# Moving the Silus, a block turn and a root within one head of a two-layer streaming encoder

### What does this kernel compute?

```python
u = h @ w_in          # ret q, k, v, z | att q, k, v | merge gates
# retention head: rotary on q and k, then
o = (q k^T * decay) @ v + (q @ S) * cross
y_ret = silu(z) * rmsnorm(o) * gn_g
# attention head: rmsnorm on q and k, then
p = softmax(q k^T * A_DH**-0.5 + bias)
y_att = p @ v
```

### Which lines change?

Three moves within a head; no operation is added or taken away.

- ScalarE: the Silus of tiles 0 and 1 come directly behind the exponential of the sample's scores, ahead of the copy of v of tile 2.
- VectorE: the turn of the older outputs goes from behind `low(5)` to behind the copy of `kaT`.
- GpSimd: the query root goes from behind the rotary to directly behind the key root.

```diff
@@ GpSimd, head
             pool.wait_ge(k_msr, H + 1)
             g.tensor_tensor(k_rs, k_ms, mhalf[:, 0:3], ALU.pow).then_inc(k_pow, 1)
+            pool.wait_ge(q_msr, H + 1)
+            g.tensor_tensor(q_rs, q_ms, mhalf[:, 0:3], ALU.pow).then_inc(q_pow, 1)
             pool.wait_ge(bias_full, H * 96 + 96)
...
             rotary(c)
-            pool.wait_ge(q_msr, H + 1)
-            g.tensor_tensor(q_rs, q_ms, mhalf[:, 0:3], ALU.pow).then_inc(q_pow, 1)
@@ ScalarE, head
             act.wait_ge(pair_done, H * 4 + P0)
-            for t in range(NT):
-                if t == NT - 1:
-                    act.wait_ge(maxs_ready, H + 1)
-                    exponentials(B_C, 2, PAST + P)
+            act.wait_ge(on_ready, H)
+            act.wait_ge(stp_out, H * 16)
+
+            def values(t):
                 acc(c, gr[1][t])
                 c.op(copy(vR[:, t, :], G[gr[1][t][0]][:, 0:DV]))
-            act.wait_ge(on_ready, H)
-            act.wait_ge(stp_out, H * 16)
-            for t, e in enumerate(gr[1]):
-                a.activation(zs[:, t, :], G[e[0]][:, DV:2 * DV], ACT.Silu).then_inc(acc_free[e[0]], 1)
+
+            def gates(t):
+                b = gr[1][t][0]
+                a.activation(zs[:, t, :], G[b][:, DV:2 * DV], ACT.Silu).then_inc(acc_free[b], 1)
+
+            values(0)
+            values(1)
+            act.wait_ge(maxs_ready, H + 1)
+            exponentials(B_C, 2, PAST + P)
+            gates(0)
+            gates(1)
+            values(2)
+            gates(2)
@@ VectorE, head
             low(c, 5)
-            if h >= 2:
-                outputs_turned(c, h - 2, l * HEADS + h - 1)
-
             dve.wait_ge(qss_ready, H * 6 + 6)
...
             v.tensor_copy(kaT[:, :], X[1][:, 0:TOK]).then_inc(ka_ev, 1)
+            if h >= 2:
+                outputs_turned(c, h - 2, l * HEADS + h - 1)
```

### What did one profiled run look like?

How to read it: one execution, slowest core, us unless ns; L and a number is a source line. 1 busy time by engine, 2 the same in 40 slices (tenths; PEclk the granted TensorE clock), 3 DMA queues, 4 the chain that set the end, 5 groups by cost and what they waited for, 6 DMA issues and landing times.

```text
span 1835.3 us, 34842 instructions
## 1 busy us (share of the span) xinstructions
PE 1805.8 (98%) x11810; PEld 1630.1 (89%) x11810; DVE 915.2 (50%) x1390; ACT 767.3 (42%) x1427; POOL 364.8 (20%) x459
## 2 busy tenths in 40 slices
PE   6999999999999999999999999999999999999998
PEld 5877777779999989999988777777899999999998
DVE  3455555556433575543354455555574336655333
ACT  3444444446322344432234444444463224544222
POOL 2243333332000120000023333333300003000000
PEclk9999999999999999999999999999999999999999
DMA  9778888886666634456538778888865665344432
GB/s 351 204 187 214 221 221 222 222 225 197 222 200 208 222 94 125 129 177 200 171 99 217 203 210 224 223 225 223 233 204 179 207 209 203 104 126 126 127 126 103
DMA packets 501004, 347.98 MB, mean 190 GB/s; under 512 B 201822, under 2 KB 459808, under 8 KB 500905
## 3 DMA queue, kind: packets, MB, share of 16 engines
q1 hardware_dynamic: 480784, 292.13, 55.4%
q0 software_dynamic: 12592, 44.99, 7.1%
q10 hardware_dynamic: 7526, 9.58, 1.4%
HBM read 313.56 MB, written 34.37 MB: 190 GB/s over the span
## 4 chain that ended last, share of the span: by engine, by line
PE 88%; issue 7%; DVE 2%; POOL 1%; ACT 1%; ACTq 0%; DMA 0%; POOLq 0%; DVEq 0%
PE G L1471 51%; PE G L1495 25%; PE X L1599 7%; PE X L1431 2%; PE X L1518 2%; DVE hlo L1127 0%; POOL prob L644 0%; DVE hlo L1126 0%; ACT zs L878 0%; DMA crow<-in_c_sample_dram 0%; DVE rstd L1105 0%; DVE hp L1121 0%; PE X L1512 0%; POOL qkR L643 0%; DVE wlo L1037 0%
## 5 line engine op out<-in xcount | busy, mean ns | idle before, releaser
L1037 DVE TENSOR_TENSOR wlo<-raw,whi 128x1024 fp32r<-128x1024 f32 x369 | 460.6, 1248 | 670.1 <-ACT whi L739 669.3
L739 ACT ACTIVATE whi<-raw 128x1024 fp32r<-128x1024 f32 x369 | 390.9, 1059 | 758.6 <-PE G L1471 448.5
L1495 PE MATMUL G<-whi,hhi 128*128 128x512 f32 x832 | 337.8, 406 | 8.1 <-DVE hlo L1127 4.4
L1495 PE MATMUL G<-wlo,hhi 128*128 128x512 f32 x832 | 325.9, 392 | 0.0
L1495 PE MATMUL G<-whi,hlo 128*128 128x512 f32 x832 | 325.5, 391 | 0.0
L1471 PE MATMUL G<-hhi,whi 128*128 128x384 f32 x768 | 259.2, 338 | 2.6 <-DVE hlo L1127 2.6
L1471 PE MATMUL G<-hhi,wlo 128*128 128x384 f32 x768 | 256.9, 334 | 0.0
L1471 PE MATMUL G<-hlo,whi 128*128 128x384 f32 x768 | 256.8, 334 | 0.0
L1495 PEld LDWEIGHTS G<-whi,hhi 128*128 128x128 f32 x832 | 156.6, 188 | 61.9 <-issue 17.0
L1471 PE MATMUL G<-ysp,whi 128*128 128x384 f32 x768 | 196.6, 337 | 0.0
L1495 PEld LDWEIGHTS G<-wlo,hhi 128*128 128x128 f32 x832 | 156.5, 188 | 34.6
(11 more groups left out here) (206 smaller groups left out, 2343.2 us busy)
## 6 DMA issues: line engine op xcount, KB each, us to landing
raw<-in_w_in_dram SPq DMA_DIRECT2D x256, 128.0 KB
raw<-in_w_in_dram SPq DMA_DIRECT2D x128, 256.0 KB
raw<-in_w_up_dram SPq DMA_DIRECT2D x64, 512.0 KB
raw<-in_w_down_dram SPq DMA_DIRECT2D x64, 512.0 KB
raw<-in_w_in_dram SPq DMA_DIRECT2D x49, 512.0 KB
kc<-in_cache_attn_k_dram SPq DMA_DIRECT2D x64, 256.0 KB, 6.9
vc<-in_cache_attn_v_dram SPq DMA_DIRECT2D x32, 512.0 KB, 7.7
st<-in_state_ret_dram POOLq DMA_DIRECT2D x32, 512.0 KB, 5.8
```

Source lines behind the costliest of these rows:

```text
L739: return a.activation(out, in_, ACT.Copy)
L1037: v.tensor_tensor(wlo[:, j % SPLIT, :, :], raw[:, j % RAW, :, :], whi[:, j % SPLIT, :, :].bitcast(F32), ALU.subtract).then_inc(blk_split, 1)
L1495: ins = t.matmul(B[b][:, :], x[:, kp * WK + k, n * P:(n + 1) * P], w[:, k, :], start=first and k == 0 and x is hhi and w is w_hi, stop=las ...
```

### How long did it take before?

| what | value |
|---|---|
| median of 3 runs | 1837.69 us (1836.99 to 1837.89) |
| profiled execution, its span | 1836.93 us, 1835.3 us |
| TensorE matmul busy | 1805.8 us (98%) |
| VectorE, ScalarE, GpSimd busy | 50%, 42%, 20% |
| granted TensorE clock, mean | 0.998 of full speed |
| share of TensorE in the chain that ended last | 88%, "issue" 7% |
| DMA | 190 GB/s over the span |
| one turn of outputs (VectorE, at 313.38 us) | 0.97 us |

### What did the forecast say?

TensorE was taken to bound the heads, its matmuls filling 98% of the span. 14 borders at about 0.42 us gave 5.9 us (0.3%), the other moves nothing: 1831.8 us, range 1828.8 to 1835.2.

### Faster or slower?

Change in run time: +5.2%.

With the change the kernel takes 1932.68 us (median of 4 runs, 1930.26 to 1933.26) against 1837.53 us for the kernel before: ratio 1.0517, 95% interval 1.0504 to 1.053. It is 95 us slower, where a gain of 6 us was forecast.

The account below looks back on a forecast made before the run.

Parts of the forecast that it names:

- off TensorE's path: VectorE, in the heads: the 0.97 us turn moves into 3.01 us of VectorE idling for the query root, costing TensorE nothing.
- the scores' read behind the turn: VectorE, in the heads: with the turn moved, the scores are read somewhat earlier, which nothing waits for; no size given.
- The Silus: At 14 head borders, earlier Silus free bank 0 sooner, covering TensorE's wait: about 0.42 us each, 5.9 us together.
- The third Silu: At head borders, the Silu for bank 1 is wanted a tile later and stays in time; no cost.
- The feared way to slower: All 16 heads: query root's 0.86 us delays the rotary, up to 0.5 us a head, about 1845 us; slower chance 0.05.

### Why was the prediction wrong?

**The main cause.** The change made the kernel 95 us slower because the turn of the older outputs also releases a DMA queue. SyncE's queue waits for that turn before it fetches the last head's outputs, and the next head's weight loads stand behind that wait. In one head the turn came 9.05 us later, counted from VectorE's work before it, and the loads started 6.2 us behind the turn in both kernels, so they came 9 us later too; this happens in the 12 of the 16 heads that turn older outputs. Shown from both sides: the turn moved alone made the kernel 1945.1 us; with VectorE's order untouched and only the semaphore raised late it was 1939.7 us (one run each); with the turn left late but the queue's wait for it in the heads gone it was 1830.9 us; with the turn put back and the other moves kept, 1830.4 us.

**The step that failed.** The prediction held that the turn is off TensorE's path, since its 0.97 us fit into 3.01 us in which VectorE stood idle, and so put nothing for it into its sum. That asks only whether the mover's own engine has room, and there it was right: the scores' read behind the turn still waits for TensorE. It did not ask who waits for the turn. The only waiter that mattered was no compute engine: in the kernel before, the load queue already stood 127.6 us in 14 waits for such turns, 12 of them for the one that was moved; that row is not in the prediction. With the change it became 222.7 us.

**Where the 95 us lie.** TensorE waits 12 times for the samples' scaled queries, 72.3 us. The queries are late because VectorE, in its order, first splits block 0 of the next head, and that block is what the queue brought late: a late prefetch for the next head stops work of the current one. Behind one such wait of 6.01 us TensorE then ran at a granted clock of 0.50, that is 1.2 of 2.4 GHz, for 4.86 us. In the twelve heads the matmuls between the wait and the next turns took 87.4 us, where they took 64.7 us before and 59.9 us with the turn put back; the 64.7 us still hold the waits for the Silu. So the slow clock cost 27.5 us. Against the kernel before, 72.3 + 22.7 = 95.0 us are accounted for, of 96.1 us between the spans.

The Trainium skill ("TensorE: Matmul & The Clock Gate", section "What's actually happening") describes a half-rate state after idleness and a return to the full clock by activity. This trace agrees, with 0.50 behind the idle 6.01 us and 0.99 from 4.86 us later.

**What was right.** The Silus were judged rightly. With the turn put back they and the root gained 7.8 us together (ratio 0.9958, interval 0.9941 to 0.9975), where the prediction had 5.9 us with bounds of 2.8 and 8.8. At one border the second matmul into the freed bank came 0.47 us sooner, for which the prediction took 0.42 us; 14 borders make 6.6 us. The third Silu stayed in time, as said.

**The feared way to slower** was the query root ahead of the rotary, about 1845 us (its price of up to 0.5 us a head came from no row). It did not come: with that root ahead and the turn at its old place the kernel took 1830.4 us. The slower side was named by the wrong mechanism, and so its chance of 0.05 and the upper bound of 1835.2 us were far too sure.

### What carries over to other kernels?

Before an instruction is moved later, list every engine and DMA queue that waits for its semaphore, and what else stands behind that wait in the same queue; the idle time of its own engine answers only half of the question. A queue that issues prefetches in program order should not wait for late work ahead of them: here one load that depended on a 0.97 us turn held back all weights of a head, and bringing back an older head's outputs made the wait needless. A queue's own row among the waits (127.6 us here before anything was changed) tells how closely it follows another engine, even where nothing is lost by it yet.

### What did the runs show of the hardware?

An idle stretch of TensorE cost more than its length here. Behind 6.01 us without a matmul the granted clock was 0.50 for 4.86 us, and the matmuls of 512 columns, 0.23 us apart at the full clock (331.70 to 331.93 with the turn put back), came 0.43 us apart (310.26 to 310.69). Against the same matmuls with the turn put back, that added 2.3 us a head in the mean to each wait of 6.0 us, nearly two fifths more. How much it added varied: the matmuls behind the wait took 6.58 to 7.96 us from head to head, as the full clock came back sooner or later.
